# Channel sums of a long convolution's normalisation: GpSimd partial sums, fewer products with ones, and reordered halves of two output slabs

## Chip, cores and metric

The kernel runs on one core of a Trainium2 chip. The metric is the device time of a run in microseconds (us); less is better. PE is the matrix engine (PEld its weight loads), DVE the vector engine, ACT the scalar engine, POOL is GpSimd, and SP only issues transfers.

## What is computed

Two transformer blocks on 256 tokens of width 1024. The change lies in the first block's mixer, in the part that normalises the output of a 31-tap convolution over 512 channels; each token needs the mean and the variance over the channels:

```python
def conv_module(a, b, conv_w, conv_b, ln_w, ln_b):
    u = a * jax.nn.sigmoid(b)
    y = lax.conv_general_dilated(u, conv_w[:, None, :], ..., feature_group_count=CONV_CH) + conv_b
    mu = jnp.mean(yf, axis=-1, keepdims=True)
    var = jnp.mean(jnp.square(yf - mu), axis=-1, keepdims=True)
    yn = (yf - mu) * lax.rsqrt(var + EPS) * ln_w + ln_b
    return jax.nn.silu(yn)
...
    merged = jnp.concatenate([y_conv, y_ret], axis=-1).astype(h.dtype)
    return merged @ w_out
```

After it come a cross-attention over a memory, an MLP, and a second block of another kind.

## The kernel before

All weights stream through a ring of four slabs of 128x2048 elements. For each slab ACT makes a rounded copy (`hi`, line 1227) and DVE the remainder (`lo`, line 1719, an instruction that reads `w_ring` and `w_hi`, both in SBUF), and PE forms each product as three (lines 609 to 611: high x high, high x low, low x high). Each engine's program is a list written out by hand; engines wait for each other on counting semaphores only, and every engine takes its list strictly in order. SP loads the next slab when PE has used the one in its place.

The convolution is computed by DVE, channels on the partitions: the 512 channels are four groups of 128, and `c_acc` is 128 partitions x 4 groups x 256 tokens. Its 124 steps (lines 1862 and 1865) are placed between other work; `conv_step` counts them. A sum over channels is therefore a sum over partitions and over the four groups. PE makes it by products with a matrix of ones: for each half of the tokens (`tb`) four products are added up in PSUM, one for each group (line 973), and so the sum stands on every partition. DVE takes the mean off (line 1986), ACT squares the result into `c_sq` (line 1402), and PE sums the squares with a column of ones (line 982). DVE turns that into the scales 1/sqrt (lines 1990 and 1723 to 1727), puts them on a diagonal (line 1756), and PE's `spread` (line 750) turns the diagonal into a row on every partition. DVE multiplies by it (line 1996), ACT applies gain, bias and silu (line 1412) and makes the high part (line 1416), and DVE the low part (line 2001, `conv_lo`, one count for each half of the tokens).

The four slabs of the mixer's output weights (`I_OUT1` to `I_OUT1 + 3`) are used in the order of `OUT1_ORDER`: the first two multiply the retention's half of the features, the last two the convolution's. `form_b_rows` is the loop over a slab: `kks` picks the row blocks (two in a slab), `tbs` the token halves; a row block and a token half are six matmuls. PE fills the time of the normalisation with the first two slabs. The third waits for `conv_lo`.

GpSimd has no work in this stretch: after its last `memset` at 125 us (line 597) it waits until 242 us.

Of the kernel before, what the change touches and what calls it, by code (L numbers as in the profile page):

```python
# [32 lines left out]
ALU = mybir.AluOpType  # L33
AX_X = mybir.AxisListType.X

P = 128
D = 1024
S = 256
TB = S // P
KD = D // P  # L40
HALF = D // 2
# [6 lines left out]
CONV_W = 31  # L48
# [32 lines left out]
I_OUT1 = 27  # L81
# [45 lines left out]
OUT1_ORDER = (2, 3, 0, 1)  # L127
# [37 lines left out]
def weight_count(i):  # L165

    return i + 1 if i < I_M2 else i


def build(nc, a, out):  # L170

    with ExitStack() as ctx:
# [3 lines left out]
        def at(name, shape, off, dt=F32):  # L176
            assert off + int(np.prod(shape[1:])) <= ARENA_WORDS, (name, off)
            return nc.alloc_sbuf_tensor_at(name, shape, dt, offset=ARENA + 4 * off)

        def new(name, shape, dt=F32):  # L180
            t = at(name, shape, cursor[0], dt)
            cursor[0] += -(-int(np.prod(shape[1:])) // 8) * 8
            return t
# [27 lines left out]
        ones = new("ones", [P, P])  # L211
# [14 lines left out]
        c_acc = new("c_acc", [P, 4, S])  # L226
# [7 lines left out]
        m1 = cursor[0]  # L234
# [15 lines left out]
        qkr = at("qkr", [P, TB, HALF], kv0 + 3 * D)  # L250
        ry_sq = at("ry_sq", [P, TB, HALF], kv0 + 3 * D)
        c_sq = at("c_sq", [P, 4, S], t0)
        c_out = at("c_out", [P, 4, S], t0)


# [55 lines left out]
        def tok(b):  # L311
            return ps[:, b, :]

        def feat(b):
            return ps[:, 4 + b, :]
# [22 lines left out]
        def sem(name):  # L338
            return ctx.enter_context(nc.semaphore(name))

        w_loaded = [sem(f"w_loaded{s}") for s in range(RING)]
        hi_done, lo_done, slab_used = sem("hi_done"), sem("lo_done"), sem("slab_used")
# [19 lines left out]
        sig_ready, u_ready, rg_ready, rv_ready, qk_ready = (sem(x) for x in ("sig_ready", "u_ready", "rg_ready", "rv_ready", "qk_ready"))  # L362
# [1 line left out]
        ret_s, dec_ready, s_dec_ready, ret_pv = sem("ret_s"), sem("dec_ready"), sem("s_dec_ready"), sem("ret_pv")  # L364
        ry_centred, ry_squared, ry_ready, ry_t = sem("ry_centred"), sem("ry_squared"), sem("ry_ready"), sem("ry_t")
        ret_hi, ret_lo = sem("ret_hi"), sem("ret_lo")
        conv_step = sem("conv_step")
        conv_mean, conv_centred = sem("conv_mean"), sem("conv_centred")
        conv_squared, conv_var, conv_normed = sem("conv_squared"), sem("conv_var"), sem("conv_normed")
        conv_out, conv_hi, conv_lo = sem("conv_out"), sem("conv_hi"), sem("conv_lo")  # L370
# [144 lines left out]
        def _(pool):  # L515
# [80 lines left out]
            pool.wait_ge(ws_loaded, 16)  # L596
            pool.memset(ws_t[CHUNK:P, :, 0:CHUNK], 0.0).then_inc(ws_masked, 1)
            pool.wait_ge(ws_masked, 1)
            pool.wait_ge(xo_ready, XA_HEADS)
            pool.memset(y3_pad[:, :, 0:CONV3 - 1], 0.0).then_inc(pad3_ready, 1)  # L600
            load_gain(G_FINAL)
# [3 lines left out]
        def _(pe):  # L605
            def mm3(o, left, right, first, last):

                (lh, ll), (rh, rl) = left, right
                pe.matmul(o, lh, rh, start=first, stop=False)  # L609
                pe.matmul(o, lh, rl, start=False, stop=False)  # L610
                return pe.matmul(o, ll, rh, start=False, stop=last)  # L611

            def slab(i, n):
                s = PLACE[i]
                return tuple(w[:, s, :].rearrange("p (k n) -> p k n", n=n) for w in (w_hi, w_lo))
# [37 lines left out]
            def form_b_rows(i, k0, xt, tbs, first, last, step=0, n=D, kks=None):  # L653

                pe.wait_ge(lo_done, weight_count(i) + step)
                wh, wl = slab(i, n)
                nk = SLAB // n
                for kk in kks or range(nk):
                    for tb in tbs:
                        t = slice(tb * P, (tb + 1) * P)  # L660
                        for half in range(n // HALF):
                            c = slice(half * HALF, (half + 1) * HALF)
                            mm = mm3(tok(2 * tb + half) if n == D else None, (xt[0][:, k0 + kk, t], xt[1][:, k0 + kk, t]),
                                     (wh[:, kk, c], wl[:, kk, c]), first and kk == 0, last and kk == nk - 1)
                return mm
# [78 lines left out]
            def spread(m, bank):  # L744

                pe.wait_ge(ones_set, 1)
                pe.wait_ge(const_ready, 1)
                for tb in range(TB):
                    pe.wait_ge(diag_ready, 2 * m + tb + 1)
                    mm = pe.matmul(bank[:, tb * P:(tb + 1) * P], ones[:, :], diag[:, tb, :], start=True, stop=True)  # L750
                mm.then_inc(row_t, 1)
# [66 lines left out]
            x_t, m_t = (xh, xl), (mem_h, mem_l)  # L818
# [5 lines left out]
            def first(w, xt, k, b, start, stop):  # L824

                return pe.matmul(first_out[:, b, :], w[:, k, b * P:(b + 1) * P], xt[:, k, :], start=start, stop=stop)  # L826

            for m, (k0, k1) in enumerate(CHUNKS):
# [13 lines left out]
                if m > 1:  # L842
                    for k in range(k0, k1):
                        pe.wait_ge(mix_lo, k + 1)
                        for b in range(2):
                            mm = first(first_h, xl, k, b, False, k == KD - 1)
# [118 lines left out]
                values_slab(I_V2 + j, j, m2_t)  # L965

            pe.wait_ge(const_ready, 3)
            pe.wait_ge(conv_step, 4 * CONV_W)
            pe.wait_ge(ret_lo, 1)
            pe.wait_ge(k2_lo, 4)  # L970
            for tb in range(TB):
                for c in range(4):
                    mm = pe.matmul(feat(3 - 2 * tb)[:, 0:P], ones[:, :], c_acc[:, c, tb * P:(tb + 1) * P], start=c == 0, stop=c == 3)
                mm.then_inc(conv_mean, 1)

            pe.wait_ge(ret_lo, 1)
            pe.wait_ge(v2_lo, 2)
            form_b_rows(I_OUT1, 2 * OUT1_ORDER[0], x_t, (0,), True, False)
            pe.wait_ge(conv_squared, 2)
            for tb in range(TB):  # L980
                for c in range(4):
                    mm = pe.matmul(feat(0)[:, tb:tb + 1], c_sq[:, c, tb * P:(tb + 1) * P], ones[:, 0:1], start=c == 0, stop=c == 3)
            mm.then_inc(conv_var, 1)
            pe.wait_ge(v2_lo, 4)
            form_b_rows(I_OUT1, 2 * OUT1_ORDER[0], x_t, (1,), True, False).then_inc(slab_used, 1)
            spread(ROW_CONV, feat(2))
            form_b_rows(I_OUT1 + 1, 2 * OUT1_ORDER[1], x_t, (0, 1), False, False).then_inc(slab_used, 1)
            pe.wait_ge(conv_lo, 1)
            for j in (2, 3):
                mm = form_b_rows(I_OUT1 + j, 2 * OUT1_ORDER[j], x_t, (0,), False, j == 3)  # L990
# [125 lines left out]
            for g in range(SGU_GROUPS):  # L1116
                for tb in range(TB):
                    o = feat(g // 2)[:, (g % 2) * S + tb * P:(g % 2) * S + (tb + 1) * P]
                    mm = pe.matmul(o, vg[:, tb, g * P:(g + 1) * P], ws_t[:, g, :], start=True, stop=True)
# [12 lines left out]
            for n, br in enumerate(BRANCH_ORDER):  # L1132
                for half in range(2):
# [17 lines left out]
                    for kk in range(4):  # L1151
                        for tb in range(TB):
                            t = slice(tb * P, (tb + 1) * P)
                            mm = mm3(feat(2 + tb), (y_h[br][:, kk, t], y_l[br][:, kk, t]), (wh[:, kk, :], wl[:, kk, :]), kk == 0, kk == 3)
# [54 lines left out]
            for kk in range(2):  # L1209
                mm = mm3(feat(3)[:, 0:S], (ff_h[:, 2 + kk, P:S], ff_l[:, 2 + kk, P:S]), (wh[:, kk, D - S:D], wl[:, kk, D - S:D]), kk == 0, kk == 1)  # L1210
# [495 lines left out]
        def _(dve):  # L1706
            count = [0]

            def after(ins):

                count[0] += 1
                ins.then_inc(dve_step, 1)
                dve.wait_ge(dve_step, count[0])
# [73 lines left out]
            def boundary(n, upd, last_slab, use, r, nxt):  # L1787


                _, update_block = update(upd, last_slab)  # L1790
                lo(nxt)
                for tb in range(TB):
                    update_block(tb)
                    raw_split_lo(n, tb)
                lo(nxt + 1)
                lo(nxt + 2)
                if n != R_MLP:
                    token_scales(use, r)
                if n == R_XA:
                    dve.wait_ge(k1_hi, 1)  # L1800
                    dve.tensor_tensor(k_split[0][1][:, :, :], kT[:, :, :], k_split[0][0][:, :, :].bitcast(F32), ALU.subtract).then_inc(k1_lo, 1)
                if n not in (R_XA, R_MLP):
                    lo(nxt + 3)
# [17 lines left out]
            for i in (1, 2):  # L1821
                for b in range(2):
                    dve.wait_ge(*((hi_done, i + 1) if b else (part_hi, i + 4)))
                    c = slice(b * SLAB // 2, (b + 1) * SLAB // 2)
# [62 lines left out]
            t = [rope_t[:, j, :, :].rearrange("p t (g f) -> p t g f", f=ROPE_HALF) for j in range(4)]  # L1887
# [94 lines left out]

            for tb in range(TB):
                t = slice(tb * P, (tb + 1) * P)
                dve.wait_ge(conv_mean, tb + 1)
                dve.scalar_tensor_tensor(c_acc[:, :, t], feat(3 - 2 * tb)[:, 0:P].unsqueeze(1).broadcast_to([P, 4, P]), -1.0 / HALF,
                                         c_acc[:, :, t], ALU.mult, ALU.add).then_inc(conv_centred, 1)
            lo(28)
            dve.wait_ge(conv_var, 1)
# [4 lines left out]
            for tb in range(TB):  # L1994
                t = slice(tb * P, (tb + 1) * P)
                dve.tensor_tensor(c_acc[:, :, t], c_acc[:, :, t], feat(2)[:, t].unsqueeze(1).broadcast_to([P, 4, P]), ALU.mult).then_inc(conv_normed, 1)
            lo(29)
            for tb in range(TB):
                t = slice(tb * P, (tb + 1) * P)
# [93 lines left out]


            _, update_block = update(UPD[I_FF1], I_SBQK - 1, r_mlp)
            lo(I_SBQK)
            dve.wait_ge(gain_product, 1)
# [102 lines left out]
            for tb in range(TB):  # L2200
                dve.wait_ge(vg_ready, tb + 1)
                six, two = bn6[:, 6 * tb:6 * tb + 6], bn2[:, 2 * tb:2 * tb + 2]
                v, y, t = nv[:, tb:tb + 1], ny[:, tb:tb + 1], nt[:, tb:tb + 1]
# [242 lines left out]
```

## Time and profile before

| | |
|---|---|
| median of 3 runs | 914.07 us (914.02 to 915.09) |
| span of the profiled execution | 910.9 us |
| PE busy | 901.4 us (99%) |
| DVE, ACT, POOL busy | 661.6, 504.2, 24.3 us |
| the chain that ended last | PE 92%, DVE 5%, DMA 2% |

The profiled execution's own time is known by its span, from its first to its last instruction; a timed run lies 3.2 us above that. In a timeline each row begins with the start and the duration in us of one or several like instructions of one engine, and brackets at its end give idle time ahead of it and what ended it. Matmuls overlap: a row's duration is longer than the distance to the next start. A product of two fp32 operands shows as two passes, so x16 is eight instructions.

### The profile page before, as it was taken

To read this page: it belongs to the slowest core of one execution; us is meant where nothing else is said; L and a number is where in the kernel's file an instruction comes from. 1 tells how busy PE (TensorE), PEld (TensorE's weight loads), DVE (VectorE), ACT (ScalarE), POOL (GpSimd) and SP (SyncE) were. 2 spreads that over 40 slices of the span, in tenths; PEclk is the share of its full clock that TensorE was granted. 3 is DMA by queue.
4 is the path that set the end of the run, shared out by engine and by line. 5 is a ranking of instruction groups with operands and counts; after the bars stand their busy time and mean duration, and the time that the engine had idled before them with its cause. 6 is when DMAs were issued, how large, how long until landed. Compare 5 with 4: busy or idle time off the path is not lost.

```text
span 910.9 us, 12836 instructions
## 1 busy us (share of the span) xinstructions
PE 901.4 (99%) x5160; PEld 787.4 (86%) x5160; DVE 661.6 (73%) x920; ACT 504.2 (55%) x584; POOL 24.3 (3%) x69
## 2 busy tenths in 40 slices
PE   9999999999999999999999999999999999999997
PEld 8888998889888888888888988888899888888886
DVE  5799999987577666656967996646686676565665
ACT  6796435655555444445656757744464654544444
POOL 1600010000000000000000000000000000000000
PEclk9999999999999999999999999999999999999999
DMA  9746555454355666654755455455453456666551
GB/s 353 253 159 223 183 199 185 139 185 140 92 186 186 195 199 197 190 185 153 238 188 183 159 166 183 152 175 187 173 185 103 144 183 191 196 193 197 189 185 47
DMA packets 101280, 164.38 MB, mean 180 GB/s; under 512 B 2736, under 2 KB 71088, under 8 KB 101104
## 3 DMA queue, kind: packets, MB, share of 16 engines
q1 hardware_dynamic: 100528, 161.71, 54.2%
q0 software_dynamic: 560, 1.84, 0.7%
q8 instruction: 34, 0.56, 0.3%
q10 hardware_dynamic: 144, 0.16, 0.1%
q14 instruction: 14, 0.11, 0.0%
HBM read 162.65 MB, written 1.05 MB: 180 GB/s over the span
## 4 chain that ended last, share of the span: by engine, by line
PE 92%; DVE 5%; DMA 2%; ACT 1%; issue 1%; SPq 0%; DVEq 0%; ACTq 0%
PE ps L609 20%; PE ps L611 19%; PE ps L610 19%; PE ps L646 18%; PE ps L650 9%; DVE w_lo L1719 1%; DVE c_acc L1865 1%; DMA w_ring<-in_w_in 1%; PE ps L737 1%; DMA head_raw<-in_head 1%; PE ps L857 0%; ACT w_hi L1227 0%; PE ps L774 0%; DVE mem_l L1734 0%; PE ps L826 0%
## 5 line engine op out<-in xcount | busy, mean ns | idle before, releaser
L1719 DVE TENSOR_TENSOR w_lo<-w_ring,w_hi 128x2048 fp32r<-128x2048 f32 x146 | 333.4, 2288 | 114.2 <-ACT w_hi L1227 113.2
L1227 ACT ACTIVATE w_hi<-w_ring 128x2048 fp32r<-128x2048 f32 x146 | 278.6, 1911 | 88.3 <-DMA w_ring<-in_w_in 27.3
L646 PE MATMUL ps<-xx,w_hi 128*128 128x512 f32 x720 | 171.8, 391 | 0.3
L646 PEld LDWEIGHTS ps<-xx,w_hi 128*128 128x128 f32 x720 | 133.3, 188 | 27.4 <-issue 0.7
L609 PE MATMUL ps<-w_hi,xx 128*128 128x512 f32 x304 | 120.2, 395 | 0.0
L611 PE MATMUL ps<-w_hi,xx 128*128 128x512 f32 x304 | 118.6, 390 | 0.0
L610 PE MATMUL ps<-w_lo,xx 128*128 128x512 f32 x304 | 118.5, 390 | 0.0
L650 PEld LDWEIGHTS ps<-xx,w_lo 128*128 128x128 f32 x720 | 92.3, 191 | 3.5
L650 PE MATMUL ps<-xx,w_lo 128*128 128x256 f32 x720 | 93.4, 283 | 0.0
L609 PE MATMUL ps<-w_hi,ff_h 128*128 128x512 f32 (+1 forms) x218 | 84.7, 389 | 0.0
L610 PE MATMUL ps<-w_lo,ff_h 128*128 128x512 f32 (+1 forms) x218 | 84.6, 388 | 0.0
L611 PE MATMUL ps<-w_hi,ff_l 128*128 128x512 f32 (+1 forms) x218 | 84.4, 387 | 0.0
L611 PEld LDWEIGHTS ps<-w_hi,xx 128*128 128x128 f32 x304 | 57.1, 188 | 12.1
L609 PEld LDWEIGHTS ps<-w_hi,xx 128*128 128x128 f32 x304 | 57.1, 188 | 11.7 <-issue 0.5
L610 PEld LDWEIGHTS ps<-w_lo,xx 128*128 128x128 f32 x304 | 57.2, 188 | 11.1
L609 PE MATMUL ps<-xx,w_hi 128*128 128x256 f32 x200 | 56.9, 285 | 0.0
L610 PE MATMUL ps<-xx,w_hi 128*128 128x256 f32 x200 | 56.6, 283 | 0.0
L611 PE MATMUL ps<-xx,w_lo 128*128 128x256 f32 x200 | 56.6, 283 | 0.0
L1865 DVE SCALAR_TENSOR_TENSOR c_acc<-u_pad,cols,c_acc 128x256 f32<-128x256 f32 x120 | 49.3, 476 | 0.2 <-DVE stat L1727 0.2
L611 PEld LDWEIGHTS ps<-w_hi,ff_l 128*128 128x128 f32 x218 | 40.9, 188 | 8.5
L609 PEld LDWEIGHTS ps<-w_hi,ff_h 128*128 128x128 f32 x218 | 41.0, 188 | 8.1 <-DVE ff_l L2080 0.2
L610 PEld LDWEIGHTS ps<-w_lo,ff_h 128*128 128x128 f32 x218 | 41.0, 188 | 7.6
(339 smaller groups left out, 1335.9 us busy)
## 6 DMA issues: line engine op xcount, KB each, us to landing
w_ring<-in_w_in SPq DMA_DIRECT2D x34, 1024.0 KB, 5.1
w_ring<-in_mlp_up_w SPq DMA_DIRECT2D x16, 1024.0 KB, 5.6
w_ring<-in_mlp_down_w SPq DMA_DIRECT2D x16, 1024.0 KB, 4.9
w_ring<-in_w_gate_ffn SPq DMA_DIRECT2D x11, 1024.0 KB, 5.3
w_ring<-in_w_up_ffn SPq DMA_DIRECT2D x11, 1024.0 KB, 5.3
w_ring<-in_w_down_ffn SPq DMA_DIRECT2D x11, 1024.0 KB, 4.9
w_ring<-in_xkv_w SPq DMA_DIRECT2D x8, 1024.0 KB, 5.4
w_ring<-in_w_out SPq DMA_DIRECT2D x8, 1024.0 KB, 4.8
```

The source lines that it names most:

```text
L609: pe.matmul(o, lh, rh, start=first, stop=False)
L610: pe.matmul(o, lh, rl, start=False, stop=False)
L611: return pe.matmul(o, ll, rh, start=False, stop=last)
L646: pe.matmul(feat(bank + b), wh[:, k, b * P:(b + 1) * P], xx[:, k, :, :].rearrange("p e t -> p (e t)"), start=k == 0, stop=False)
L650: mm = pe.matmul(feat(bank + b)[:, 0:S], wl[:, k, b * P:(b + 1) * P], xx[:, k, 0, :], start=False, stop=k == KD - 1)
L737: mm = pe.transpose(ps[:, bank, (k - k0) * P:(k - k0 + 1) * P], h[:, tb, k * P:(k + 1) * P], ident[:, :])
L1227: act.activation(w_hi[:, s, :], w_ring[:, s, :], ACT.Copy).then_inc(hi_done, 1)
L1719: dve.tensor_tensor(w_lo[:, s, :], w_ring[:, s, :], w_hi[:, s, :].bitcast(F32), ALU.subtract).then_inc(lo_done, 1)
L1865: ins = dve.scalar_tensor_tensor(c_acc[:, c, :], win, tap, c_acc[:, c, :], ALU.mult, ALU.add)
```

## The change

Before each of the two channel sums GpSimd adds the four groups up: two groups to two in one instruction of 512 elements, then one to one in an instruction of 256, into a new tile `c_part` (it lies where the sigmoids of the gate were). PE then needs one product for the mean, over all 256 tokens, and two for the variance. PE waits for `c_summed`, GpSimd for the end of the convolution and for both squares. The variance products move behind both token halves of the first output slab, and the spread moves between the two row blocks of the second.

```diff
+        c_part = at("c_part", [P, 2, S], m1)
...
+            def channel_sum(x):
+
+                after(pool.tensor_tensor(c_part[:, :, :], x[:, 0:2, :], x[:, 2:4, :], ALU.add))
+                pool.tensor_tensor(c_part[:, 0, :], c_part[:, 0, :], c_part[:, 1, :], ALU.add).then_inc(c_summed, 1)
+
+            pool.wait_ge(u_ready, 2)
+            pool.wait_ge(conv_step, 4 * CONV_W)
+            channel_sum(c_acc)
+            pool.wait_ge(conv_mean, 1)
+            pool.wait_ge(conv_squared, 2)
+            channel_sum(c_sq)
             pool.wait_ge(xo_ready, XA_HEADS)
...
             pe.wait_ge(const_ready, 3)
-            pe.wait_ge(conv_step, 4 * CONV_W)
             pe.wait_ge(ret_lo, 1)
             pe.wait_ge(k2_lo, 4)
-            for tb in range(TB):
-                for c in range(4):
-                    mm = pe.matmul(feat(3 - 2 * tb)[:, 0:P], ones[:, :], c_acc[:, c, tb * P:(tb + 1) * P], start=c == 0, stop=c == 3)
-                mm.then_inc(conv_mean, 1)
-
-            pe.wait_ge(ret_lo, 1)
+            pe.wait_ge(c_summed, 1)
+            pe.matmul(feat(3)[:, 0:S], ones[:, :], c_part[:, 0, :], start=True, stop=True).then_inc(conv_mean, 1)
+
             pe.wait_ge(v2_lo, 2)
             form_b_rows(I_OUT1, 2 * OUT1_ORDER[0], x_t, (0,), True, False)
-            pe.wait_ge(conv_squared, 2)
-            for tb in range(TB):
-                for c in range(4):
-                    mm = pe.matmul(feat(0)[:, tb:tb + 1], c_sq[:, c, tb * P:(tb + 1) * P], ones[:, 0:1], start=c == 0, stop=c == 3)
-            mm.then_inc(conv_var, 1)
             pe.wait_ge(v2_lo, 4)
             form_b_rows(I_OUT1, 2 * OUT1_ORDER[0], x_t, (1,), True, False).then_inc(slab_used, 1)
+            pe.wait_ge(c_summed, 2)
+            for tb in range(TB):
+                mm = pe.matmul(feat(0)[:, tb:tb + 1], c_part[:, 0, tb * P:(tb + 1) * P], ones[:, 0:1], start=True, stop=True)
+            mm.then_inc(conv_var, 1)
+            form_b_rows(I_OUT1 + 1, 2 * OUT1_ORDER[1], x_t, (0, 1), False, False, kks=(0,))
             spread(ROW_CONV, feat(2))
-            form_b_rows(I_OUT1 + 1, 2 * OUT1_ORDER[1], x_t, (0, 1), False, False).then_inc(slab_used, 1)
+            form_b_rows(I_OUT1 + 1, 2 * OUT1_ORDER[1], x_t, (0, 1), False, False, kks=(1,)).then_inc(slab_used, 1)
             pe.wait_ge(conv_lo, 1)
```

On DVE the two centring instructions now both wait for the one mean product and read it from one bank; the order of DVE, ACT and SP stays as it was.

PE before, from the mean products to the second output slab; `xx` holds the mixer's features, and "..." stands for the rest of a run of 12 matmuls:

```order
L973 MATMUL ps<-c_acc,ones 128x128 x8
L609 MATMUL ps<-w_hi,xx 128x512
...
L611 MATMUL ps<-w_hi,xx 128x512
L982 MATMUL ps<-ones,c_sq 128x1 x8
L609 MATMUL ps<-w_hi,xx 128x512
...
L611 MATMUL ps<-w_hi,xx 128x512
L750 MATMUL ps<-diag,ones 128x128 x2
L609 MATMUL ps<-w_hi,xx 128x512
```

PE in the changed kernel at the same place (lines 622 to 624 are the three products there); the first "..." stands for the rest of 24 matmuls, the second for the rest of 12:

```order
L984 MATMUL ps<-c_part,ones 128x256
L622 MATMUL ps<-w_hi,xx 128x512
...
L624 MATMUL ps<-w_hi,xx 128x512
L992 MATMUL ps<-ones,c_part 128x1 x2
L622 MATMUL ps<-w_hi,xx 128x512
...
L624 MATMUL ps<-w_hi,xx 128x512
L763 MATMUL ps<-diag,ones 128x128 x2
L622 MATMUL ps<-w_hi,xx 128x512
```

Between the spread and the third slab 24 matmuls stood before and 12 stand now; between the mean and the variance products it was 12 and is 24.

POOL in the changed kernel, from its second set of transfers to its end:

```order
L593 DMA b_sp<-in_b_spatial 128x512
L598 MEMSET ws_t 64x4x64
L603 TENSOR_TENSOR c_part<-c_acc 128x512
L604 TENSOR_TENSOR c_part<-c_part 128x256
L603 TENSOR_TENSOR c_part<-c_sq 128x512
L604 TENSOR_TENSOR c_part<-c_part 128x256
L613 MEMSET y_pad 128x4x2
L522 DMA gain<-in_final_g 128x1024
```

The four additions are new; what stood on either side of them keeps its order.

## Rows read from the trace of the kernel before

**Rows 1.** The page: busy time of each engine, and the chain that ended last.

```profile
span 910.9 us, 12836 instructions
PE 901.4 (99%) x5160; PEld 787.4 (86%) x5160; DVE 661.6 (73%) x920; ACT 504.2 (55%) x584; POOL 24.3 (3%) x69
...
PE 92%; DVE 5%; DMA 2%; ACT 1%; issue 1%; SPq 0%; DVEq 0%; ACTq 0%
```

**Rows 2.** Timeline of PE, 155 to 192 us: start, duration, instruction.

```profile
166.35 1.95 PE L973 MATMUL ps<-c_acc,ones 128*128 128x128 f32 x16
168.05 0.48 PE L609 MATMUL ps<-w_hi,xx 128*128 128x512 f32 x1
...
170.87 1.84 PE L982 MATMUL ps<-ones,c_sq 128*128 128x1 f32 x16
172.57 0.47 PE L609 MATMUL ps<-w_hi,xx 128*128 128x512 f32 x1
...
175.42 0.61 PE L750 MATMUL ps<-diag,ones 128*128 128x128 f32 x4
175.78 0.48 PE L609 MATMUL ps<-w_hi,xx 128*128 128x512 f32 x1
...
181.32 0.39 PE L609 MATMUL ps<-w_hi,xx 128*128 128x512 f32 x1
```

**Rows 3.** Timeline of DVE, 155 to 192 us.

```profile
160.62 3.24 DVE L1865 SCALAR_TENSOR_TENSOR c_acc<-u_pad,cols,c_acc 128x256 f32<-128x256 f32 x8
163.79 2.27 DVE L1719 TENSOR_TENSOR w_lo<-w_ring,w_hi 128x2048 fp32r<-128x2048 f32 x1
166.00 2.47 DVE L1914 TENSOR_TENSOR v_l<-ps,v_h 128x512 fp32r<-128x512 f32 x4
168.39 1.27 DVE L1986 SCALAR_TENSOR_TENSOR c_acc<-ps,c_acc 128x512 f32<-128x512 f32 x2
169.59 2.27 DVE L1719 TENSOR_TENSOR w_lo<-w_ring,w_hi 128x2048 fp32r<-128x2048 f32 x1
172.75 0.16 DVE L1990 TENSOR_SCALAR stat<-ps 128x2 f32<-128x2 f32 x1 [0.89 <-PE ps L982]
...
174.91 0.48 DVE L1756 TENSOR_SCALAR diag<-ident,stat 128x128 f32<-128x128 f32 x2
...
179.47 0.68 DVE L2001 TENSOR_TENSOR xx<-c_out,xx 128x512 fp32r<-128x512 f32 x1
180.07 2.28 DVE L1719 TENSOR_TENSOR w_lo<-w_ring,w_hi 128x2048 fp32r<-128x2048 f32 x1
```

**Rows 4.** Timeline of POOL, 20 to 50 us.

```profile
28.78 2.33 POOL L570 TENSOR_SCALAR turns<-turns 128x32 f32<-128x32 f32 x1
...
31.58 0.25 POOL L573 TENSOR_TENSOR ang<-ang 128x32 f32<-128x32 f32 x1
...
37.01 0.20 POOL L555 TENSOR_TENSOR pt<-stat 128x2 f32<-128x2 f32 x1
...
43.01 2.73 POOL L581 CAST dist<-dist_i 128x256 f32<-128x256 int32 x1
...
46.61 0.56 POOL L583 TENSOR_TENSOR dist<-dist 128x128 f32<-128x128 f32 x1
...
47.44 0.56 POOL L585 COPY dist<-dist 128x128 f32<-128x128 f32 x1
```

**Rows 5.** Timeline of DVE, 20 to 50 us.

```profile
28.67 2.29 DVE L1719 TENSOR_TENSOR w_lo<-w_ring,w_hi 128x2048 fp32r<-128x2048 f32 x1 [0.65 <-ACT w_hi L1227]
...
31.48 0.68 DVE L1839 TENSOR_TENSOR u_pad<-ps,r_row 128x512 f32<-128x512 f32 x1
...
43.21 2.28 DVE L1719 TENSOR_TENSOR w_lo<-w_ring,w_hi 128x2048 fp32r<-128x2048 f32 x1
```

**Rows 6.** Timeline of ACT, 155 to 192 us: the squares.

```profile
169.09 1.23 ACT L1402 ACTIVATE c_sq<-c_acc 128x512 f32<-128x512 f32 x2 [1.46 <-DVE c_acc L1986]
```

**Rows 7.** Windows: length, busy time of PE, PEld, DVE, ACT, POOL, granted clock, DMA.

```profile
905.00:908.00 3.00, 0.00 (x0) 0.00 (x0) 2.38 (x9) 1.66 (x6) 0.00 (x0) 1.00 0.43 175
909.00:910.00 1.00, 0.00 (x0) 0.00 (x0) 0.00 (x0) 0.00 (x0) 0.00 (x0) 0.50 1.00 389
```

More of the change, by code:

```diff
@@ L366, in build @@
         ret_hi, ret_lo = sem("ret_hi"), sem("ret_lo")
-        conv_step = sem("conv_step")
+        conv_step, c_summed = sem("conv_step"), sem("c_summed")
         conv_mean, conv_centred = sem("conv_mean"), sem("conv_centred")
@@ L1984, in _ @@
                 t = slice(tb * P, (tb + 1) * P)
-                dve.wait_ge(conv_mean, tb + 1)
-                dve.scalar_tensor_tensor(c_acc[:, :, t], feat(3 - 2 * tb)[:, 0:P].unsqueeze(1).broadcast_to([P, 4, P]), -1.0 / HALF,
+                dve.wait_ge(conv_mean, 1)
+                dve.scalar_tensor_tensor(c_acc[:, :, t], feat(3)[:, t].unsqueeze(1).broadcast_to([P, 4, P]), -1.0 / HALF,
                                          c_acc[:, :, t], ALU.mult, ALU.add).then_inc(conv_centred, 1)
```

## The prediction

> **What bounds the kernel now.** I read the page's busy shares first, then the chain of waits, then the timelines of PE, DVE, ACT and POOL from 155 to 192 us, where the diff lies. PE is busy for 901.4 us of a span of 910.9 us and makes up 92% of the chain that ended last [rows 1]. So at this place only what PE executes, and what PE waits for, can move the end. In the stretch around the change PE has no idle time at all [rows 2]: the mean products start at 166.35, the first output slab's first half at 168.05, the variance products at 170.87, its second half at 172.57, the spread of the scales at 175.42, the second output slab at 175.78, and the third, which needs the normalised convolution, at 181.32. DVE, ACT and POOL matter only where they would now make PE wait.
>
> **What is removed.** The eight mean products show as 16 passes that take from 166.35 to 168.05, 1.70 us; the eight variance products as 16 passes from 170.87 to 172.57, again 1.70 us, 0.106 us a pass [rows 2]. In their place stand one product over 256 columns (two passes) and two of the one-column form (four passes, 4 x 0.106 = 0.43 us). Two passes cost between 0.21 us (as the passes above) and 0.45 us (two matmuls of 512 columns: 24 take 5.54 from 175.78 on, the first 12 after another operation 2.82, 12 more thus 2.73); I take 0.35. PE's own work falls by 1.70 + 1.70 - 0.35 - 0.43 = 2.6 us. That is the most that can be won, and three waits stand against it.
>
> **The first new wait: the sums of the convolution.** PE could take its mean product at 166.35. The last convolution step ends at about 163.87 (the eight steps start at 160.62 and take 3.24), but DVE starts the next weight remainder at 163.79, before that end, and runs it until 166.06 [rows 3]. It reads two SBUF tensors. What such a remainder does to GpSimd is in the early rows: GpSimd's cast of 256 elements started at 43.01, DVE's remainder at 43.21; the cast took 2.73 us and ended at 45.74, 0.25 us after the remainder's end at 45.49 [rows 4, 5]. With the small operation of 28.78 it is the same: 2.33 us, ended at 31.11, 0.15 us after the remainder that ended at 30.96 [rows 4, 5]. So I let GpSimd's first addition do its work only from 166.06. After that DVE works on the value remainders, one input of which is PSUM; beside such a one (31.48) GpSimd's addition at 31.58 took its usual 0.25 us [rows 4, 5], so nothing more holds it.
>
> The Trainium skill (SBUF, "Who interferes with whom") says that a DVE instruction with two SBUF inputs and a GpSimd instruction that reads SBUF exclude each other for a whole instruction, and that the issue order decides who waits. This case's rows agree as far as they go (2.73 us for a cast beside a 2.28 us remainder); by that rule the rival in which the additions run beside the remainder cannot occur.
>
> The additions themselves (512 elements, then 256) have no row. Undisturbed, 2 elements take 0.20 us and 32 take 0.25 [rows 4], 1.7 ns an element; 128 elements took 0.56, which from the 32 is 3.2 ns an element, but beside convolution steps, where a plain copy of 128 took 0.56 too [rows 4], so that row is mostly waiting. I take 2.2 ns, nearer the undisturbed rows, with both ends kept. Then: 0.10 after the lock's end + 512 x 2.2 ns = 1.23; a gap of 0.10; 0.20 + 256 x 2.2 ns = 0.76; in all 2.09, done at 168.15, PE starts at 168.20. Ends: 1.71 (167.82) and 2.86 (168.97). PE stands still for 1.85 us; queued behind the wait are all the output slabs, though the first needs nothing of the convolution.
>
> The Trainium skill (GPSIMD Engine Reference, "Performance versus the Vector engine") gives 4497 ns for an addition of 2048 fp32 elements on GpSimd, 2.2 ns an element with the fixed part in it. No run here has shown that size; with the fixed part taken out the pair of additions would be some 0.1 us shorter, and the sum below an estimated 915.1 in place of 915.3.
>
> **The second: the sums of the squares.** From PE's mean product on: its end is 0.60 later, DVE centres for 1.20 and then starts its next remainder (before, 168.39 to 169.59), which lasts 2.27 [rows 3]; so that runs from +1.83 to +4.10. The squares end at about +2.6 (before, ACT's end at 170.32 is 1.93 after the centring's start [rows 6]), inside it, so the same 2.09 is added from +4.10: done at +6.19, PE at +6.24. PE is there after its product (0.35) and 24 matmuls (2.82 + 2.73) at +5.90. Wait: 0.34; none at the fast end, 1.11 at the slow end.
>
> **The third: the normalised convolution.** Before, the spread is 4.55 us after the variance products, now 0.43 + 2.85 = 3.28: DVE's scales (variance end 172.70 to diagonals 175.39, 2.7 us [rows 3]) still just fit beside 12 matmuls. From the spread's start to the first split half of the convolution took 175.42 to 180.15 [rows 2, 3], and PE can take it at +4.78. Before, PE had 24 matmuls there and came 1.1 us later than that; now 12 of them stand ahead of the spread, and PE comes after 0.36 + 2.82 = 3.2, so it waits 1.6 us. The reordering fills one gap and opens this one.
>
> **The sum.** From the mean product's start to the third slab's: 5.90 + 0.34 + 3.28 + 4.78 = 14.30. 168.20 + 14.30 = 182.50, against 181.32: 1.2 us later. After this the order is unchanged and hangs on PE; the next remainder for PE ends 2.2 us after the first split half, PE needs it 2.7 us after, so nothing is added. In bounds: fast additions 167.82 + 13.96 - 181.32 = +0.5; slow 168.97 + 13.96 + 1.11 - 181.32 = +2.7. The span of the profiled execution becomes 912.1; the timed runs, median 914.07, lie 3.2 us above that span for what is around it, which the diff does not touch. Forecast: 915.3, between 914.5 and 916.8 by the bounds.
>
> **The rivals.**
> GpSimd not held: it works beside the remainder and has its sum at 163.95 + 1.33 + 0.10 + 0.76 = 166.14. The mean starts at 166.35; centring waits for DVE's value remainders until 168.39 as before [rows 3], the squares end at 170.32, their sum at 172.6, and PE is there at 172.25. The third slab starts at 166.35 + 13.96 + 0.35 = 180.66, 0.7 us earlier: 913.4. For it: PE's work does fall. Against: rows 4 and 5.
>
> Additions in proportion to the 128-element row (4.4 ns an element, 2.24 and 1.12 us): the sum is there at 169.57 and the second wait is 1.7: 169.57 + 13.96 + 1.71 - 181.32 = +3.9, 918.0. This is the slower side; it decides from 2.6 ns an element on, where +1.83 is passed. For it: the only addition of that size in the trace; against: the copy beside it.
>
> GpSimd gets SBUF first: it adds from 163.95, the remainder starts at 165.3 and ends at 167.55, and the second addition follows at 168.25; DVE's value remainders and the centring come about 1 us later, so the second wait grows to some 1.3: +2.2, 916.3. Against it: the remainder starts 0.08 before the last step ends.
>
> The clock falls in the new gaps. In the trace it stayed at 1.00 (2.4 GHz) through the 3 us without matmuls from 905 to 908 and stood at 0.50 (1.2 GHz) from 909 on [rows 7]. The gaps here are 1.85 and 1.6 us, so I doubt it; if it did, 24 matmuls at half pace would be 5.5 us more, 920.8.
>
> **How the numbers follow.** The forecast 0.72, GpSimd not held 0.10, slow additions 0.08, GpSimd first 0.04, the clock 0.02, and 0.04 for a gain of up to the whole 2.6 us (911.5), if the convolution's chain is shorter than I read it. A measurement of this kernel tells about 0.2%, 1.83 us, from no change. The forecast case passes +1.83 only above 2.6 ns an element, a fifth of it, 0.14; with slow additions, GpSimd first and the clock that is 0.28 slower. Faster by 1.83: 0.05. Within: 0.67. The range leaves out the whole-gain case and part of GpSimd not held below, part of the slow additions and the clock above: 913.2 to 917.7.
>
> **What would show it.** In the changed kernel's timeline POOL's first addition should start at about 163.95 and last until about 167.3; PE should idle for 1.85 us before the single mean product, for 0.3 before the variance products and for 1.6 before the third output slab. If the first addition ends by 165.4 the lock is wrong, and the time with it; if PE does not wait before the third slab, the third step is.

## The result, and the profile after

The changed kernel takes 914.87 us (median of 20 runs), the kernel before in the same comparison 913.51 (20 runs); the ratio is 1.0015, 95% interval 1.0008 to 1.0022, or +1.4 us with 0.7 to 2.0. One run of the kernel before, 1116.24 us, was a slow one and is not in the ratio. The forecast was 915.3, that is +1.2 on a median of 914.07.

PE's part of the chain that ended last fell from 92% to 81%, DVE's rose from 5% to 15%, and POOL, which had no part in it, has 1% [rows 1]: at PE's first new wait the chain is now followed back through GpSimd's first addition into DVE's convolution steps and remainders, which run beside PE. The page of the changed kernel:

```profile
span 912.8 us, 12789 instructions
PE 900.3 (99%) x5134; PEld 785.7 (86%) x5134; DVE 661.7 (72%) x920; ACT 503.9 (55%) x584; POOL 31.4 (3%) x73
...
PE 81%; DVE 15%; ACT 1%; issue 1%; POOL 1%; DMA 1%; SPq 0%; DVEq 0%; POOLq 0%; ACTq 0%
```

PE is busy for 1.1 us less, and the span is 1.9 us longer. The longest of PE's waits in the changed kernel (engine, line, what for: us in total, times, longest):

```profile
PE ps L984 <- POOL c_part L604: 1.7, 1, 1.7
PE ps L622 <- DVE xx L2010: 1.4, 1, 1.4
PE ps L839 <- ACT xx L1300: 1.1, 1, 1.1
...
```

The first two are new. The third lies in the first 9 us, where the first slab's parts come in. There PE waited 1.0 us in the trace of before, and from 1.5 to 2.8 us in the eight experiments below, whatever was changed. In four of the ten traces (experiments 2, 6, 7 and 8) the granted clock also fell there, to between 0.50 and 0.58 from 10 to 13 us; PE is ready for the mean product at 168.98 to 169.23 in these, and at 166.35 to 167.59 in the other six. So spans of single profiles differ by up to 3 us for a reason outside the change; between the two main traces it is 0.68 us (167.03 against 166.35). I therefore compare the traces by the distance from where PE is ready for the mean product (the last start of the products before it plus 0.23) to the start of the third output slab. Before it was 166.35 to 181.32, 14.97 us [rows 2]. The changed kernel's PE, 155 to 196 us, and below it a row of the kernel before:

```profile
166.80 0.39 PE L624 MATMUL ps<-w_hi,mem_l 128*128 128x512 f32 x1
168.84 0.67 PE L984 MATMUL ps<-c_part,ones 128*128 128x256 f32 x2 [1.65 <-POOL c_part L604]
169.16 0.58 PE L622 MATMUL ps<-w_hi,xx 128*128 128x512 f32 x1
...
174.59 0.39 PE L624 MATMUL ps<-w_hi,xx 128*128 128x512 f32 x1
175.06 0.60 PE L992 MATMUL ps<-ones,c_part 128*128 128x1 f32 x4
...
178.38 0.61 PE L763 MATMUL ps<-diag,ones 128*128 128x128 f32 x4
...
181.36 0.39 PE L624 MATMUL ps<-w_hi,xx 128*128 128x512 f32 x1
183.17 0.50 PE L622 MATMUL ps<-w_hi,xx 128*128 128x512 f32 x1 [1.42 <-DVE xx L2010]
...
190.11 1.03 PE L750 MATMUL ps<-ident,h 128*128 128x128 f32 x8
```

```profile
188.12 1.03 PE L737 MATMUL ps<-ident,h 128*128 128x128 f32 x8
```

PE is ready at 167.03 and the third slab starts at 183.17: 16.14 us, 1.17 more than before; the working said 1.18. The transposes behind the mixer (`ident,h`) follow the third slab's start by 6.94 us, before by 6.80; from there to the end of the span it is 722.7 us, before 722.8. So of the longer span 0.68 us lie ahead of this place, 1.31 in it and nothing behind it. GpSimd's four additions, and the remainders and centring of DVE beside them:

```profile
164.72 3.17 POOL L603 TENSOR_TENSOR c_part<-c_acc 128x512 f32<-128x512 f32 x1 [38.29 <-DVE c_acc L1874]
167.97 0.73 POOL L604 TENSOR_TENSOR c_part<-c_part 128x256 f32<-128x256 f32 x1
171.65 2.54 POOL L603 TENSOR_TENSOR c_part<-c_sq 128x512 f32<-128x512 f32 x1 [2.95 <-ACT c_sq L1411]
174.27 0.73 POOL L604 TENSOR_TENSOR c_part<-c_part 128x256 f32<-128x256 f32 x1
```

```profile
164.47 2.27 DVE L1728 TENSOR_TENSOR w_lo<-w_ring,w_hi 128x2048 fp32r<-128x2048 f32 x1
...
169.55 1.29 DVE L1995 SCALAR_TENSOR_TENSOR c_acc<-ps,c_acc 128x512 f32<-128x512 f32 x2 [0.41 <-PE ps L984]
170.75 2.28 DVE L1728 TENSOR_TENSOR w_lo<-w_ring,w_hi 128x2048 fp32r<-128x2048 f32 x1
```

Both 512-element additions start inside a remainder and end 1.15 and 1.16 us after it (166.74 to 167.89, 173.03 to 174.19): the same rest, though one began 2.0 us and the other 1.4 us ahead of the remainder's end. If the two instructions merely shared the memory, the longer overlap would leave the shorter rest. The theory to test was that three things make the 1.2 us: the lock that delays the sums, the chain from the mean to the normalised convolution, which now starts later, and the reordering, which leaves PE too little work in front of its end.

### The profile page after: what moved, and what is told of

Its sections match the earlier page's. It is cut to its first block, busy times and chain, and to the rows that moved or that the text cites. A ratio compares the mean times of both kernels' runs of the same rounds, so it can differ in the third digit from the quotient of the medians.

```text
span 912.8 us, 12789 instructions
## 1 busy us (share of the span) xinstructions
PE 900.3 (99%) x5134; PEld 785.7 (86%) x5134; DVE 661.7 (72%) x920; ACT 503.9 (55%) x584; POOL 31.4 (3%) x73
## 4 chain that ended last, share of the span: by engine, by line
PE 81%; DVE 15%; ACT 1%; issue 1%; POOL 1%; DMA 1%; SPq 0%; DVEq 0%; POOLq 0%; ACTq 0%
PE ps L659 18%; PE ps L622 16%; PE ps L623 16%; PE ps L624 16%; PE ps L663 9%; DVE c_acc L1874 5%; DVE w_lo L1728 5%; PE ps L750 1%; PE ps L870 1%; DVE mem_l L1743 1%; POOL c_part L603 1%; DMA head_raw<-in_head 1%; PE ps L839 1%; PE ps L873 0%; DVE s_dec L1916 0%
```

## The experiments

**1. The mean by four products, no GpSimd.** From the kernel before:

```diff
-            for tb in range(TB):
-                for c in range(4):
-                    mm = pe.matmul(feat(3 - 2 * tb)[:, 0:P], ones[:, :], c_acc[:, c, tb * P:(tb + 1) * P], ...)
-                mm.then_inc(conv_mean, 1)
+            for c in range(4):
+                mm = pe.matmul(feat(3)[:, 0:S], ones[:, :], c_acc[:, c, :], start=c == 0, stop=c == 3)
+            mm.then_inc(conv_mean, 1)
```

DVE's centring reads the one bank, as in the changed kernel.

> From the kernel before: no GpSimd sums and no reordering; only the mean is made by four products over 256 columns in place of eight over 128. My theory (PE's list sets the end where no wait stands): two passes over 256 columns took 0.32 us in the changed kernel (168.84 to 169.16), so eight take 1.28 in place of 1.70, the mean is there before DVE gets to centring (168.39), and everything after is 0.4 us earlier: about -0.4 us, no new wait on PE. The rival (what bounds this place is the chain conv, mean, squares, variance, and PE's removed passes are worth nothing): the variance products wait for the squares and start at 170.87 as before, change 0.

Measured: ratio 1.0008 (0.9999 to 1.0017), no change that can be told; by the distance it is 14.95 us, before 14.97. My expectation failed, and not for the rival's reason. PE does not wait for the squares; the passes are dearer than I had read:

```profile
167.59 1.89 PE L972 MATMUL ps<-c_acc,ones 128*128 128x256 f32 x8
169.13 0.58 PE L609 MATMUL ps<-w_hi,xx 128*128 128x512 f32 x1
169.55 0.40 PE L610 MATMUL ps<-w_lo,xx 128*128 128x512 f32 x1
...
172.06 1.84 PE L981 MATMUL ps<-ones,c_sq 128*128 128x1 f32 x16
```

Eight passes take 1.54 and the matmul behind them 0.42 instead of 0.32; the variance products start 4.47 us after the mean products, before 4.52 [rows 2]. The pair of passes, which I had priced by a distance of 0.32, costs 0.42 with what it leaves to the next matmul: half as many products of double width are worth 0.05 us. Whether PE's removed time is worth anything here this run can't say; it removed almost none.

**2. The reordering alone.** From the kernel before, with all sixteen products:

```diff
-            [variance products between the halves of the first slab]
             form_b_rows(I_OUT1, 2 * OUT1_ORDER[0], x_t, (1,), True, False).then_inc(slab_used, 1)
+            [variance products]
+            form_b_rows(I_OUT1 + 1, 2 * OUT1_ORDER[1], x_t, (0, 1), False, False, kks=(0,))
             spread(ROW_CONV, feat(2))
-            form_b_rows(I_OUT1 + 1, 2 * OUT1_ORDER[1], x_t, (0, 1), False, False).then_inc(slab_used, 1)
+            form_b_rows(I_OUT1 + 1, 2 * OUT1_ORDER[1], x_t, (0, 1), False, False, kks=(1,)).then_inc(slab_used, 1)
```

> From the kernel before: PE's order of the changed kernel (variance products behind both halves of the first slab, spread between the row blocks of the second), with all sixteen products and no GpSimd. My theory (PE's wait ahead of the third slab comes from the reordering): variance products at 173.6, spread at 178.2, third slab at 178.2 + 4.78 = 182.95 in place of 181.32, so +1.6 us, with a PE gap of about 1.6 there and none elsewhere. The rival (the reordering only fills gaps, GpSimd's sums are all that costs): 0.

Measured: 1.0016 (1.0007 to 1.0024), +1.5 us. PE's timeline:

```profile
169.09 1.95 PE L973 MATMUL ps<-c_acc,ones 128*128 128x128 f32 x16
...
176.33 1.84 PE L984 MATMUL ps<-ones,c_sq 128*128 128x1 f32 x16
...
180.88 0.61 PE L750 MATMUL ps<-diag,ones 128*128 128x128 f32 x4
...
185.67 0.50 PE L609 MATMUL ps<-w_hi,xx 128*128 128x512 f32 x1 [1.45 <-DVE xx L2002]
```

From 169.09 to 185.67 it is 16.58, +1.61. The third slab starts 4.79 after the spread, as in the changed kernel; before it was 5.90, with 24 matmuls in between, where now 12 leave PE waiting. The rival (0) is out: without any GpSimd sum the new order costs as much as the whole change.

**3. GpSimd's sums alone.** From the changed kernel, with PE's order of before:

```diff
             form_b_rows(I_OUT1, 2 * OUT1_ORDER[0], x_t, (0,), True, False)
+            pe.wait_ge(c_summed, 2)
+            [two variance products]
             pe.wait_ge(v2_lo, 4)
             form_b_rows(I_OUT1, 2 * OUT1_ORDER[0], x_t, (1,), True, False).then_inc(slab_used, 1)
-            [wait, variance products, first row block of the second slab]
             spread(ROW_CONV, feat(2))
-            form_b_rows(I_OUT1 + 1, 2 * OUT1_ORDER[1], x_t, (0, 1), False, False, kks=(1,)).then_inc(slab_used, 1)
+            form_b_rows(I_OUT1 + 1, 2 * OUT1_ORDER[1], x_t, (0, 1), False, False).then_inc(slab_used, 1)
```

> From the changed kernel: GpSimd's sums and the three products stay, PE's order is that of the kernel before (variance products between the halves of the first slab, spread ahead of the second). My theory: first wait as in the changed kernel, 1.8 us; second wait 174.4 - 171.3 = 3.1 us; none ahead of the third slab; +2.3 us against the kernel before, +1.1 against the changed one. The rival (the sums come early enough once they aren't placed behind 24 matmuls): second wait under 1 us, about 0. A second rival: a gap of 3.1 us lets the clock fall, then +5 or more, seen in the granted clock.

Measured: 1.0044 (1.0027 to 1.006), +4.0 us. The second wait is as expected; what follows it is not:

```profile
175.31 1.01 PE L990 MATMUL ps<-ones,c_part 128*128 128x1 f32 x4 [2.73 <-POOL c_part L604]
176.18 0.77 PE L622 MATMUL ps<-w_hi,xx 128*128 128x512 f32 x1
...
181.44 0.86 PE L763 MATMUL ps<-diag,ones 128*128 128x128 f32 x4
182.06 0.47 PE L622 MATMUL ps<-w_hi,xx 128*128 128x512 f32 x1
```

Twelve matmuls take 5.26 us (176.18 to 181.44) in place of 2.85. In the windows (length, busy PE, PEld, DVE, ACT, POOL, granted clock, DMA) the clock stands at half, 1.2 in place of 2.4 GHz, for five full microseconds of it, while PE had done three matmuls in 172 to 175:

```profile
172.00:175.00 3.00, 0.57 (x3) 0.15 (x1) 1.33 (x1) 3.00 (x2) 2.92 (x2) 1.00 0.00 0
176.00:181.00 5.00, 5.00 (x13) 3.95 (x14) 2.26 (x13) 0.00 (x0) 0.00 (x0) 0.50 0.01 3
182.00:188.00 6.00, 6.00 (x29) 4.99 (x28) 5.66 (x5) 4.88 (x11) 0.00 (x0) 1.00 0.54 175
```

So two of the three theories hold at once: the wait of my own working, and the falling clock of the second rival. By the distance (167.35 to 187.62, 20.27) this execution is 5.30 us behind the kernel before, more than the median says: with 919.28 us it was the second longest of six.

**4. The same with the gap filled.** To part the two:

```diff
+            for n in range(10):
+                pe.matmul(feat(0)[:, S:S + P], ones[:, :], ones[:, :], start=True, stop=True)
             pe.wait_ge(c_summed, 2)
```

> From the kernel with GpSimd's sums in the old order of PE (gpsimd_alone): ten products of ones with ones, whose result nobody reads, run in PE's second wait, which stood still for 2.73 us. If the idle gap let the clock fall, the granted clock stays at 1.00 in this stretch, the 12 matmuls behind the variance products take 2.8 us in place of 5.1, and the time is +2.3 us against the kernel before, in place of +3.3 to +7. The rival (something else slowed these matmuls): they again take 5 us.

Measured: 1.0023 (1.0012 to 1.0034), +2.1 us. The clock stays up and the matmuls take 2.82 us (175.92 to 178.74):

```profile
172.53 2.40 PE L989 MATMUL ps<-ones 128*128 128x128 f32 x20
175.46 0.61 PE L992 MATMUL ps<-ones,c_part 128*128 128x1 f32 x4 [0.53 <-POOL c_part L604]
175.92 0.48 PE L622 MATMUL ps<-w_hi,xx 128*128 128x512 f32 x1
...
178.74 0.63 PE L763 MATMUL ps<-diag,ones 128*128 128x128 f32 x4
```

```profile
176.00:182.00 6.00, 6.00 (x30) 4.94 (x30) 4.85 (x16) 1.83 (x5) 0.00 (x0) 1.00 0.33 103
```

Work that nobody reads makes this place 3.05 us shorter by the distance (17.22 in place of 20.27). By the ratios it is 1.9 us, with intervals (2.5 to 5.5 us and 1.1 to 3.1) that overlap. The sums alone, without the clock, are +2.1 by the ratio and +2.25 by the distance; +2.3 was worked out. In the changed kernel the reordering gives back 1.1 us of that, though by itself it costs 1.6: it takes the second wait down to 0.24 and opens the third, 1.58.

**5. The value remainders ahead of the weight remainder.** From the changed kernel, on DVE:

```diff
-            lo(27)
             value_rests(1, v2_lo)
+            lo(27)
```

> From the changed kernel: DVE makes the value remainders (one input in PSUM) ahead of the weight remainder of the first output slab, so no DVE instruction with two SBUF inputs runs when GpSimd's first sum begins. Lock theory: the first addition takes 1.2 to 1.4 us in place of 3.17, the sum is there 2.2 us after the convolution's end, PE's mean product starts without a wait; but the weight remainder ends 2.2 us or more later, and PE waits for that instead, about +1.8 us against the changed kernel. The rival (GpSimd needs 3.2 us for 512 elements by itself): the first addition again takes about 3.2 us.

Measured: 1.0047 (1.0033 to 1.0061) against the kernel before, +4.3 us. The addition that had taken 3.17:

```profile
164.81 1.29 POOL L603 TENSOR_TENSOR c_part<-c_acc 128x512 f32<-128x512 f32 x1 [38.30 <-DVE c_acc L1874]
```

```profile
167.10 0.63 PE L984 MATMUL ps<-c_part,ones 128*128 128x256 f32 x2
171.56 0.47 PE L622 MATMUL ps<-w_hi,xx 128*128 128x512 f32 x1 [3.83 <-DVE w_lo L1728]
...
178.74 0.50 PE L992 MATMUL ps<-ones,c_part 128*128 128x1 f32 x4
```

```profile
173.00:175.00 2.00, 2.00 (x6) 1.51 (x6) 1.81 (x1) 2.00 (x3) 1.58 (x1) 0.50 0.00 0
```

1.29 us beside value remainders (one input in PSUM): the lock theory holds, GpSimd is not slow by itself. PE's mean product starts without a wait (167.10), but PE stands 3.83 us before the first slab, whose remainder is now late, and 24 matmuls behind that take 7.18 (171.56 to 178.74) in place of 5.54, with the clock at 0.50 from 173 to 175. That is the part of the 4.3 which I had not expected.

**6. The second remainder ahead of centring.**

```diff
+            lo(28)
             [the two centring instructions]
-            lo(28)
             dve.wait_ge(conv_var, 1)
```

> From the changed kernel: DVE makes the weight remainder of the second output slab ahead of centring, not behind it, so nothing with two SBUF inputs runs on DVE when GpSimd sums the squares. Lock theory: the addition of 512 elements of the squares takes 1.2 to 1.4 us in place of 2.54; but centring starts 1.8 us later, so the variance products start within 0.5 us of the changed kernel and the time is 0 to +0.6 us against it. The rival (the 2.54 us are GpSimd's own): the addition again takes 2.5 us and the time is about +1.8 against the changed kernel.

Measured: 1.0015 (1.0004 to 1.0026) against the kernel before, the same ratio as the changed kernel's. The squares' addition takes 1.30 in place of 2.54, but starts later:

```profile
175.55 1.30 POOL L603 TENSOR_TENSOR c_part<-c_sq 128x512 f32<-128x512 f32 x1 [4.67 <-ACT c_sq L1411]
```

By the distance (169.23 to 185.84, 16.61) it is 0.5 us behind the changed kernel, within the 0 to 0.6 expected. The lock is gone and nothing is won: DVE has the remainder to do on one side of the sum or the other.

**7. The first slab ahead of the mean product.** From the changed kernel, so that PE has work where it stood still:

```diff
-            [wait for the first sum, mean product]
             form_b_rows(I_OUT1, 2 * OUT1_ORDER[0], x_t, (0,), True, False)
+            [wait for the first sum, mean product]
             ...
             form_b_rows(I_OUT1, 2 * OUT1_ORDER[0], x_t, (1,), True, False).then_inc(slab_used, 1)
+            form_b_rows(I_OUT1 + 1, 2 * OUT1_ORDER[1], x_t, (0, 1), False, False, kks=(0,))
             [wait for the second sum, variance products]
-            form_b_rows(I_OUT1 + 1, 2 * OUT1_ORDER[1], x_t, (0, 1), False, False, kks=(0,))
-            spread(ROW_CONV, feat(2))
             form_b_rows(I_OUT1 + 1, 2 * OUT1_ORDER[1], x_t, (0, 1), False, False, kks=(1,)).then_inc(slab_used, 1)
+            spread(ROW_CONV, feat(2))
```

> From the changed kernel: PE makes the first token half of the first output slab (12 matmuls, 2.8 us) ahead of the mean product, the second half and the second slab's first row block ahead of the variance products, and the rest of the second slab ahead of the spread, so it stands still neither for the first sum nor, much, for the second. My theory (the chain from the mean to the normalised convolution sets the end): the mean product comes 1.0 us later than in the changed kernel and the third slab 1.0 to 1.3 us later; PE's gap ahead of the third slab grows to 4 us or more, with a falling clock on top: +1 us or more against the changed kernel. The rival (PE's standing still is what costs): 1.8 us won back, about -0.6 against the kernel before.

Measured: 1.0063 (1.004 to 1.0086), +5.8 us, the slowest of all:

```profile
170.18 0.47 PE L622 MATMUL ps<-w_hi,xx 128*128 128x512 f32 x1 [1.04 <-DVE v_l L1922]
...
173.01 0.60 PE L986 MATMUL ps<-c_part,ones 128*128 128x256 f32 x2
...
188.05 0.80 PE L622 MATMUL ps<-w_hi,xx 128*128 128x512 f32 x1 [4.18 <-DVE xx L2009]
```

```profile
188.00:193.00 5.00, 4.95 (x12) 3.89 (x13) 4.83 (x3) 4.71 (x5) 0.00 (x0) 0.50 0.01 2
```

PE waits for neither sum, and the rival's gain does not come: the time stands in front of the third slab, 4.18 us (and 0.81 in front of the second, whose weight remainder follows the later centring). The mean product is 4.03 us after PE was ready (168.98), 2.2 later than in the changed kernel; I had said 1.0, and had not seen that the first slab also needs two value remainders, which the mean product used to cover. The clock falls once more: 188 to 193 at 0.50, so that from the third slab to the transposes it is 9.48 us in place of 6.94. The distance is 19.07, 4.10 more than before.

**8. The additions made, not used.** From the kernel before: GpSimd's four additions as in the changed kernel; PE keeps its products and its order, and

```diff
+                dve.wait_ge(c_summed, 1)
                 dve.wait_ge(conv_mean, tb + 1)
...
+                act.wait_ge(c_summed, 2)
                 act.wait_ge(conv_normed, tb + 1)
```

> From the kernel before: GpSimd makes the four additions as in the changed kernel, but PE keeps its sixteen products and its order and uses none of them; DVE's centring waits for the first sum and ACT's silu for the second, so that nothing is overwritten early. My theory (the additions cost only where PE waits for them): 0, since the first sum is there at 168.0 and centring starts at 168.4, and the second lies under DVE's scales. The rival (GpSimd's reads hold up DVE's remainder or scales): +0.5 us or more, seen as longer DVE instructions between 163 and 176.

Measured: 1.0001 (0.9988 to 1.0013), too wide to part 0 from +0.5. A run of this kernel lies 1.7 to 1.8 us above its own span, one of the kernel before 2.0 to 2.1; by the median of the spans it is 912.4 against 911.9. The trace can tell more: one of DVE's small operations on the scales, 0.16 before, takes 0.68, and ends as GpSimd's last addition ends (176.59):

```profile
175.93 0.68 DVE L1738 TENSOR_TENSOR stat<-stat 128x2 f32<-128x2 f32 x1
```

```profile
175.85 0.74 POOL L603 TENSOR_TENSOR c_part<-c_part 128x256 f32<-128x256 f32 x1
178.64 0.68 PE L762 MATMUL ps<-diag,ones 128*128 128x128 f32 x4 [0.28 <-DVE diag L1769]
```

PE then waits 0.28 for the diagonal, for which it did not wait before [rows 2], and the distance is 15.52 (169.13 to 184.65), +0.55. Here the rival was right, in the mechanism and by the trace in the size: this GpSimd addition holds up DVE's operation. My theory, 0, failed.

## Why the prediction was right

Step by step, by the timelines above (each predicted value first):

| step | predicted | measured |
|---|---|---|
| first addition, after the remainder's end | 1.23 | 1.15 (166.74 to 167.89) |
| gap and second addition | 0.86 | 0.81 (to 168.70) |
| PE's first wait | 1.85 | 1.81 (167.03 to 168.84) |
| two passes of the mean product | 0.35 | 0.42 (with the next matmul) |
| second wait | 0.34 | 0.24 (174.82 to 175.06) |
| variance to spread | 3.28 | 3.32 |
| spread to third slab | 4.78 | 4.79 |
| PE's third wait | 1.6 | 1.58 (181.59 to 183.17) |
| third slab later by | 1.18 | 1.17 |
| PE's own work less by | 2.6 | 2.46 (14.97, and 16.14 without the three waits) |

The lock was the step that decided, and it holds both ways: with a two-input remainder on DVE the addition takes 3.17 us, without one 1.29 (experiment 5), and for the squares 2.54 against 1.30 (experiment 6). In all six traces in which the first addition was woken inside a remainder it ended 1.14 to 1.15 us after it. The choice of 2.2 ns an element between the ends of 1.7 and 3.2 is what came out: (1.30 - 0.73) / 256. From the rows alone it was in part luck; the ends would have given +0.5 and +2.7. The Trainium skill's 4497 ns for 2048 elements (GPSIMD Engine Reference, "Performance versus the Vector engine") is 2.2 ns an element; these runs agree. Its rule of exclusion (SBUF, "Who interferes with whom") agrees too, in both directions: 3.17 us for GpSimd behind a DVE remainder, 0.68 us for DVE behind a GpSimd addition (experiment 8).

The rival "GpSimd not held" is out by experiment 5; "GpSimd first" by the remainder, which started at 164.47, 0.25 ahead of the addition; "additions in proportion to the 128-element row" by 1.29 us where that row gave 2.24. The chance of a gain rested on a shorter chain; from the spread to the third slab it measured 4.79, so there is none.

What was off though it did not hurt: the clock. I gave its fall 0.02 in the changed kernel, and its trace shows 1.00 throughout the stretch, with gaps of 1.65 and 1.42. But I had argued from the end of the trace, where 3 us without matmuls left it at 1.00 [rows 7]; in experiment 3 a gap of 2.73 was followed by half clock. The argument was weaker than the number made it look. Weaker still: in the first 14 us the clock fell after waits of 1.89 and 1.67 us (experiments 2 and 8), and the first gap here is 1.65; that it held in the changed kernel's trace may have been luck. Not in the sum either was the restart after the third wait: from the third slab to the transposes of the sum it is 6.94 us (183.17 to 190.11) in place of 6.80. And the 3.2 us put between the span and a timed run were not all around the program: a run of either kernel lies 2.0 to 2.1 us above its own span, and the rest is that the profiled execution of before was a quick one. The forecast adds a difference to a median, so this does not touch it.

One question stays open: how much of PE's removed 2.5 us this place could give back at all. In the trace of before the chain is ready 1.1 us ahead of PE (180.20 against 181.32), so an estimate is 1.1 us at most for work removed behind the start of the chain. No run here shaved PE without touching the chain; experiment 1 removed 0.05 us.

## What to carry to other kernels

Before work is moved from the engine that sets the end to an idle one, follow the value, not the work: here 2.5 us of products went away, and a chain that had 1.1 us of slack became 2.3 us longer (from where PE is ready to where the third slab can start 13.85 before, 16.14 now). An instruction of GpSimd that reads SBUF should be priced with the DVE instruction that runs when it is woken; a remainder already in flight added 1.9 us to the first addition, which takes 1.3 by itself. And a reordering that fills one wait should be followed to the next one: the work that stood ahead of the third slab was the cover for everything in front of it.

## What the runs showed of the hardware

The granted clock of PE fell from 2.4 to 1.2 GHz around gaps of 2.73, 3.83 and 4.18 us (experiments 3, 5 and 7), and the matmuls that followed were 0.43 us apart in place of 0.23. At this place it stayed at 2.4 through gaps of up to 1.67 us (the first wait of experiment 4). The length of a gap alone does not decide. In experiment 2 the clock stood at 0.50 from 10 to 13 us, after a wait of 1.89; in experiment 1 it stayed at 1.00 there, after one of 2.77. What else decides, no run here shows; eight matmuls of the same kind then took 1.91 us in experiment 2 and 1.12 in experiment 1:

```profile
9.16 0.81 PE L826 MATMUL ps<-xx,w_hi 128*128 128x256 f32 x4 [1.89 <-ACT xx L1292]
...
10.62 1.91 PE L826 MATMUL ps<-xx,w_hi 128*128 128x256 f32 x8
```

```profile
9.18 0.81 PE L826 MATMUL ps<-xx,w_hi 128*128 128x256 f32 x4 [2.77 <-ACT xx L1290]
...
10.30 1.12 PE L826 MATMUL ps<-xx,w_hi 128*128 128x256 f32 x8
```

Filling a gap with products that nobody reads (experiment 4) kept the clock at 1.00 and took the ratio from 1.0044 to 1.0023. And two fp32 passes over 256 columns cost as much time as four over 128 (0.42 against 4 x 0.106), so wider products of this kind save instructions and no time.
